# Casting the weights by halves of the partitions, and LayerNorm that writes bf16 itself, in a hybrid decoder layer

**Trace summary.** One profiled execution on the slowest core, in us unless ns is written; L12 is line 12 of the kernel. 1 busy time (PEld: TensorE's weight loads), 2 busy tenths in 40 slices (PEclk: granted clock), 3 DMA queues, 4 the chain that ended last, 5 costly groups with the idle time before them and its releaser, 6 DMA issues.

```text
span 3498.5 us, 54842 instructions; the slowest of 8 cores (3470.6 to 3498.5 us)
## 1 busy us (share of the span) xinstructions
PE 3390.9 (97%) x17445; PEld 1583.1 (45%) x17445; DVE 2383.5 (68%) x3598; ACT 1700.3 (49%) x2819; POOL 1771.2 (51%) x1707
## 2 busy tenths in 40 slices
PE   4899999999999999999999999999999999999998
PEld 2444444444444444444444444444444444444444
DVE  7766756677666776755767786858768586756555
ACT  5776676666666665666644143241423324132240
POOL 4545555565555664433447374562736546254360
PEclk9899999999999999999999999999999999999999
DMA  8968988798988889766998776858668585745332
GB/s 200 159 156 211 224 207 195 216 228 213 219 209 197 227 232 227 219 166 147 274 282 268 217 229 185 236 166 233 204 194 240 173 235 189 210 163 154 136 137 79
DMA packets 446875, 704.77 MB, mean 201 GB/s; under 512 B 258338, under 2 KB 290738, under 8 KB 445892
## 3 DMA queue, kind: packets, MB, share of 16 engines
q1 hardware_dynamic: 417636, 643.06, 63.7%
q0 software_dynamic: 28960, 58.21, 10.8%
HBM read 517.62 MB, written 168.56 MB: 196 GB/s over the span
## 4 chain that ended last, share of the span: by engine, by line
PE 88%; DMA 4%; issue 2%; DVE 2%; SPq 1%; POOL 1%; ACT 1%; DVEq 0%; POOLq 0%; ACTq 0%
PE ps L678 30%; PE ps L700 17%; PE ps L612 11%; PE ps L457 6%; PE ps L633 6%; PE ps L413 5%; PE ps L645 5%; PE ps L340 3%; PE ps L342 1%; PE ps L595 1%; DMA aoT<-x 1%; PE ps L599 1%; DMA xA<-x 1%; DMA hA<-h1b 0%; DMA h<-r_scr 0%
## 5 line engine op out<-in xcount | busy, mean ns | idle before, releaser
L678 PE MATMUL ps<-sA,wr 128*128 128x512 bf16 x3520 | 789.9, 379 | 0.0
L700 PE MATMUL ps<-wfo,gT 128*128 128x512 bf16 x2816 | 610.1, 379 | 0.0
L678 PEld LDWEIGHTS ps<-sA,wr 128*128 128x128 bf16 x3520 | 344.7, 98 | 416.8 <-issue 2.7
L612 PE MATMUL ps<-hT,ring 128*128 128x512 bf16 x2048 | 467.1, 382 | 12.0 <-ACT xB L1154 5.7
L700 PEld LDWEIGHTS ps<-wfo,gT 128*128 128x128 bf16 x2816 | 275.6, 98 | 332.2
L1170 ACT COPY tA<-ps 128x512 f32<-128x512 f32 x176 | 103.1, 586 | 623.8 <-PE ps L678 623.8
L678 PE MATMUL ps<-hA,wr 128*128 128x512 bf16 x1408 | 338.9, 383 | 11.8 <-DVE gT L1760 5.3
L2165 POOL TENSOR_TENSOR tA<-tA,tC 128x512 f32<-128x512 f32 x176 | 230.1, 1307 | 223.5 <-ACT tC L1178 223.4
L2111 POOL TENSOR_TENSOR mT<-m 128x512 bf16<-128x512 f32 x128 | 186.4, 1456 | 275.0 <-DVE m L1709 266.4
L2183 POOL TENSOR_TENSOR gT<-tC,tB 128x512 bf16<-128x512 f32 x176 | 247.1, 1404 | 136.1 <-ACT tC L1192 136.0
L612 PEld LDWEIGHTS ps<-hT,ring 128*128 128x128 bf16 x2048 | 198.0, 98 | 251.4 <-issue 26.4
(11 more groups left out here) (227 smaller groups left out, 5894.5 us busy)
## 6 DMA issues: line engine op xcount, KB each, us to landing
wr<-wfi_bf SPq DMA_DIRECT2D x352, 448.0 KB, 5.0
ring<-wgb_bf SPq DMA_DIRECT2D x128, 768.0 KB, 6.8
xA<-x SPq DMA_DIRECT2D x66, 512.0 KB, 6.9
h_scr<-xA SPq DMA_DIRECT2D x64, 512.0 KB, 6.8
h<-h_scr SPq DMA_DIRECT2D x64, 512.0 KB, 6.8
h<-r_scr POOLq DMA_DIRECT2D x64, 512.0 KB, 8.8
h_scr<-h SPq DMA_DIRECT2D x64, 512.0 KB, 5.1
hr<-h_scr SPq DMA_DIRECT2D x64, 512.0 KB, 5.9
```

Source lines behind the costliest of these rows:

```text
L612: inst = e.matmul(ps[:, b + k, :], ring[:, r, kc * 256 + k * 128:kc * 256 + (k + 1) * 128], hT[g % 3][:, kc, :], start=kc == 0, stop=kc == 7)
L678: inst = e.matmul(ps[:, b + at, :], wr[n % NW][:, c // 2, c % 2, m, :], src[:, c0 + c, :], start=k < 4 and c == 0, stop=c == 3, skip_group ...
L700: inst = e.matmul(ps[:, b + n, :], gT[j][:, h * 512 + s * 128:h * 512 + (s + 1) * 128], wfo[:, j, n * 512:(n + 1) * 512], start=j == 0, st ...
```

**Old kernel.**

| | before |
|---|---|
| median of 3 runs | 3496.85 us (3488.92 to 3532.19) |
| profiled execution, its time | 3500.01 us |
| its span, slowest core | 3498.5 us (cores 3470.6 to 3498.5) |
| TensorE busy | 3390.9 us, 97% |
| VectorE, ScalarE, GpSimd busy | 68%, 49%, 51% |
| DMA traffic of one core | 704.77 MB, mean 201 GB/s |
| granted TensorE clock of the cores | 0.990 to 0.994 |

**Reference program.**

```python
h = layer_norm(concatenate([meta, x]), ln_emb_g, ln_emb_b)        # 16 + 8192 rows of 1024
proj = h @ w_in[l]                        # hq, hf, hi, hg, aq, ak, av, gates: 5888 columns
y_hg = hgrn2_mixer(hq, hf, hi, hg, ...) @ w_branch_hg[l]          # 4 heads, chunks of 128
y_att = swa_sink_attention(aq, ak, av, sinks, pos) @ w_branch_attn[l]   # window 128
g_hg, g_att = split(sigmoid(gates), 2)
mix = (g_hg * y_hg + g_att * y_att) @ w_out[l]
h = layer_norm(ALPHA * h + mix, ln1_g[l], ln1_b[l])
a, u = split(h @ w_ffn_in[l], 2)                                   # 2 x 2816 columns
h = layer_norm(ALPHA * h + (silu(a) * u) @ w_ffn_out[l], ln2_g[l], ln2_b[l])
```

**Change tried.** Each of the weights `w_aq`, `w_v` and `w_hg` was cast in four pieces of 128 partitions by 1024 columns and now is in two of 64 partitions by 4096 columns; `w_akv` in one piece instead of four; `w_o` in four of 64 by 4096 instead of eight of 128 by 1024. The gate weights and the attention branch weights of a column block stand in one row of 2560 columns and are cast by the same four DMAs, so the eight DMAs of `ba` are gone. For tiles 0 to 8 `lnB` writes bf16 into `hbf` itself, and ScalarE's cast of those tiles is gone; what waited for `hbf` waits for `lnB`. `su_zero`, which clears `A_sb`, `EX` and `EY`, runs ahead of the four steps on the lower bounds. The lists of steps of TensorE, ScalarE, VectorE, GpSimd and SyncE are all new, over the whole program.

```diff
 def cast_order():
-    order = [("akv", k) for k in range(4)] + [("qf", 0)] + [("aq", k) for k in range(4)] + [("qf", h) for h in (1, 2, 3)]
-    order += [("v", k) for k in range(4)] + [("hg", k) for k in range(4)]
+    order = [("akv", 0), ("qf", 0), ("aq", 0), ("aq", 1)] + [("qf", h) for h in (1, 2, 3)]
+    order += [("v", 0), ("v", 1), ("hg", 0), ("hg", 1)]
     for c in range(8):
-        order += [("g", c, k) for k in range(4)] + [("ba", c)]
-    order += [("o", c) for c in range(8)]
+        order += [("g", c, k) for k in range(4)]
+    order += [("o", k) for k in range(4)]
...
         def hTp(t, b):
...
-            if new(e, "hbf", t + 1):
-                e.wait_ge(S("hbf"), t + 1)
+            if new(e, "lnB", t + 1):
+                e.wait_ge(S("lnB"), t + 1)
...
         def lnB(n):
...
             B = Bemb if n <= NREAL else B1
-            e.scalar_tensor_tensor(out=xb[p0:p1, :], in0=xb[p0:p1, :], scalar=ln_stats(n)[1][p0:p1, :], in1=B[p0:p1, :],
+            y = hbf[n % 2] if n <= 8 else xb
+            if n == 2:
+                if new(e, "pmk", 1):
+                    e.wait_ge(S("pmk"), 1)
+            elif 2 < n <= 8:
+                if new(e, "hTp", n - 2):
+                    e.wait_ge(S("hTp"), n - 2)
+            e.scalar_tensor_tensor(out=y[p0:p1, :], in0=xb[p0:p1, :], scalar=ln_stats(n)[1][p0:p1, :], in1=B[p0:p1, :],
                                    op0=ALU.mult, op1=ALU.add)._wait_ge(S("lnpow"), n + 1).then_inc(S("lnB"), 1)
...
             if kind == "akv":
-                a, b = wakv[:, 2 * k:2 * k + 2, :].rearrange("p c n -> p (c n)"), w_akv[:, k * 512:(k + 1) * 512]
+                a, b = wakv[:].rearrange("p c n -> p (c n)"), w_akv
             elif kind in ("aq", "v", "hg"):
                 dst, src = {"aq": (waq, w_aq), "v": (wv, w_v), "hg": (whg, w_hg)}[kind]
-                a, b = dst[:, 2 * k:2 * k + 2, :].rearrange("p c n -> p (c n)"), src[:, k * 1024:(k + 1) * 1024]
+                p = slice(64 * k, 64 * k + 64)
+                a, b = dst[p, :, :].rearrange("p c n -> p (c n)"), src[p, :]
             elif kind == "qf":
                 a, b = ringf[:, 2048 * k:2048 * k + 2048], w_qf[k]
             elif kind == "g":
                 p = slice(32 * w[2], 32 * w[2] + 32)
-                a, b = wgb_d[k, p, 0:2048], w_g[k, p, :]
-            elif kind == "ba":
-                a, b = wgb_d[k, :, 2560:3072], w_ba[k]
+                a, b = wgb_d[k, p, 0:2560], w_gb[k, p, :]
             elif kind == "o":
-                if new(e, "hbf", 9):
-                    e.wait_ge(S("hbf"), 9)
-                a, b = wo[:, k, :], w_o[:, k * 1024:(k + 1) * 1024]
+                if new(e, "lnB", 9):
+                    e.wait_ge(S("lnB"), 9)
+                p, c = slice(64 * (k % 2), 64 * (k % 2) + 64), k // 2
+                a, b = wo[p, 4 * c:4 * c + 4, :].rearrange("p c n -> p (c n)"), w_o[p, c * 4096:(c + 1) * 4096]
```

The start of TensorE's list, before and after:

```diff
-        mhT(6); hTp(1, 0); mkv(0); fm(0, 2); mkp(6); hTp(2, 0); hTp(3, 0); hTp(4, 0); aqkv(1, 2); qf(0, 0, 0)
-        hTp(5, 2); qkp(1, 6); fm(1, 0); qf(1, 0, 2); fm(2, 0); fy(1, 4); aqkv(2, 6); fm(3, 0); hTp(6, 2); qkp(2, 0)
+        mhT(6); mkv(0); fm(0, 2); mkp(6); hTp(1, 0); fm(1, 0); hTp(2, 2); hTp(3, 0); fm(2, 0); aqkv(1, 2); fm(3, 0)
+        hTp(4, 6); hTp(5, 0); qf(0, 0, 6); qkp(1, 0); qf(1, 0, 2); mkd(5); mv_(0); fy(1, 6); hTp(6, 2); aqkv(2, 6)
```

More of the change, by code:

```diff
@@ L337, in aqkv @@
             hold_hT(t)
-            hold_casts(e, *[("aq", k) for k in range(4)], *[("akv", k) for k in range(4)])
+            hold_casts(e, ("aq", 0), ("aq", 1), ("akv", 0))
             for c in range(8):
@@ L350, in mhT @@
                 e.wait_ge(S("fw"), 2)
-            if new(e, "hbf", 1):
-                e.wait_ge(S("hbf"), 1)
+            if new(e, "lnB", 1):
+                e.wait_ge(S("lnB"), 1)
             for c in range(8):
@@ L359, in mkv @@
             bank(e, b, "mr", 1)
-            hold_casts(e, *[("akv", k) for k in range(4)])
+            hold_casts(e, ("akv", 0))
             if new(e, "ma", 6):
@@ L420, in mv_ @@
                 e.wait_ge(S("ma"), 6)
-            hold_casts(e, *[("v", k) for k in range(4)])
+            hold_casts(e, ("v", 0), ("v", 1))
             for c in range(8):
@@ L453, in vhg @@
             hold_hT(t)
-            hold_casts(e, *[("v", k) for k in range(4)], *[("hg", k) for k in range(4)])
+            hold_casts(e, ("v", 0), ("v", 1), ("hg", 0), ("hg", 1))
             for k, w in enumerate((wv, whg)):
@@ L639, in wout @@
             bank(e, b + 1, "r", t)
-            hold_casts(e, *[("o", c) for c in range(8)])
+            hold_casts(e, *[("o", k) for k in range(4)])
             if new(e, "mT_", 8 * (g + 1) + 4):
@@ L709, in tensor @@
[L709 to L713, removed]
@@ L729, in tensor @@
[L729 to L740, removed]
@@ L884, in su_tanh @@
         def su_tanh():
[L885 to L886 removed]
+            if new(e, "md", 6):
+                e.wait_ge(S("md"), 6)
             e.activation(out=cC2[:], in_=cC2[:], func=AF.Tanh, scale=0.5).then_inc(S("ma"), 1)
         def su_ln():
[L890 to L891 removed]
+            if new(e, "md", 7):
+                e.wait_ge(S("md"), 7)
             e.activation(out=c1m[:], in_=c1m[:], func=AF.Ln).then_inc(S("ma"), 1)
         def su_exp():
[L895 to L896 removed]
+            if new(e, "md", 8):
+                e.wait_ge(S("md"), 8)
             e.activation(out=cie[:], in_=cln[:], func=AF.Exp).then_inc(S("ma"), 1)
@@ L908, in su_rows @@
                 e.wait_ge(S("ma"), 4)
-            if new(e, "md", 9):
-                e.wait_ge(S("md"), 9)
+            if new(e, "md", 5):
+                e.wait_ge(S("md"), 5)
             for i in range(2):
@@ L915, in hbf_ @@
         def hbf_(t):
-            if t == 2:
-                if new(e, "pmk", 1):
-                    e.wait_ge(S("pmk"), 1)
-            elif t > 2:
+            if t > 2:
                 if t - 2 <= NPT:
@@ L964, in lnf @@
             if n == 0:
-                if new(e, "md", 8):
-                    e.wait_ge(S("md"), 8)
+                if new(e, "md", 9):
+                    e.wait_ge(S("md"), 9)
             e.activation(out=lnb[h % 2][:], in_=th[h % 2][:, 512:1024], func=AF.Ln, scale=cC2[:, h:h + 1],
@@ L1031, in ogc @@
             if g == 1:
-                if new(e, "hbf", 4):
-                    e.wait_ge(S("hbf"), 4)
+                if new(e, "lnB", 4):
+                    e.wait_ge(S("lnB"), 4)
             e.copy(out=ogT[g % 2][:, :, s * 128:(s + 1) * 128], in_=ps[:, b, :].rearrange("p (h t) -> p h t", h=4))._wait_ge(
@@ L1151, in r @@
                     e.wait_ge(S("hs%d" % k), 16 * (m - 1))
-                if new(e, "hbf", NREAL + 1):
-                    e.wait_ge(S("hbf"), NREAL + 1)
+                if new(e, "hbf", NREAL - 8):
+                    e.wait_ge(S("hbf"), NREAL - 8)
             e.activation(out=r_[:], in_=pair(b), func=AF.Copy, scale=0.5 / ALPHA)._wait_ge(S("wout"), t).then_inc(
@@ L1429, in su_lb4 @@
         def su_lb4():
-            if new(e, "md", 7):
-                e.wait_ge(S("md"), 7)
+            if new(e, "md", 8):
+                e.wait_ge(S("md"), 8)
             raw(e.tensor_scalar(out=cC2[:], in0=cC2[:], scalar1=-0.25, scalar2=0.25, op0=ALU.mult, op1=ALU.add))
@@ L1689, in ao @@
             if g == 1:
-                if new(e, "hbf", 5):
-                    e.wait_ge(S("hbf"), 5)
+                if new(e, "lnB", 5):
+                    e.wait_ge(S("lnB"), 5)
             e.tensor_tensor(out=aoT[g % 2][:, :, s * 128:(s + 1) * 128].rearrange("p j (h q) -> p h j q", q=64),
@@ L2114, in bs @@
         def bs(h):
-            if new(e, "md", 5):
-                e.wait_ge(S("md"), 5)
+            if new(e, "md", 6):
+                e.wait_ge(S("md"), 6)
             if new(e, "wbh", 16 * (h + 2)):
@@ L2216, in gpsimd @@
-        for g in range(3, 9):
-            selY(4 * g + 4); ropeC(4 * g + 7); rsn_(4 * g + 4); selY(4 * g + 5); ropeC(4 * g + 8)
-            cast('f2', 2 * g - 2); cast('f2', 2 * g - 1); cast('fo', 2 * g - 2, 1); cast('fo', 2 * g - 2, 0)
-            fw(2 * g - 2, 0); lnpow(4 * g + 13); mT_(0, g); cast('fo', 2 * g - 1, 0); selX(4 * g + 5); selX(4 * g + 6)
-            lnpow(4 * g + 14); cast('fo', 2 * g - 1, 1); mT_(1, g); rsn_(4 * g + 5); fw(2 * g - 2, 1)
-            ropeC(4 * g + 9); mT_(2, g); fw(2 * g - 2, 2); mT_(3, g); rsn_(4 * g + 6); lnpow(4 * g + 15)
-            fw(2 * g - 2, 3); mT_(4, g); lnpow(4 * g + 16); selY(4 * g + 6); mT_(5, g); fw(2 * g - 1, 0); mT_(6, g)
-            rsn_(4 * g + 7); fw(2 * g - 1, 1); mT_(7, g); selX(4 * g + 7); ropeC(4 * g + 10); fw(2 * g - 1, 2)
-            selY(4 * g + 7); selX(4 * g + 8); fw(2 * g - 1, 3)
@@ new lines, in gpsimd @@
+        cast('qf', 3); cast('v', 0); lnpow(1); lnpow(2); lnpow(3); cast('v', 1); bs(0); lnpow(4); cast('hg', 0)
+        lnpow(5); cast('hg', 1); cast('g', 0, 0); lnpow(6); ropeC(1); cast('g', 0, 1); lnpow(7); lnpow(8); bs(1)
```

(72 more changed lines are left out.)

1092 lines of the change are left out of this document (596 added, 496 removed).

**Effect.** The kernel now needs 0.59% more time.

| | before | after |
|---|---|---|
| median | 3494.64 us (4 runs) | 3518.35 us (4 runs, 3514.0 to 3623.4) |
| ratio to before, 95% interval | | 1.0059 [1.0045, 1.0073] |
| profiled execution | 3500.01 us | 3518.63 us |
| spans of its cores | 3470.6 to 3498.5, mean 3486.5 us | 3489.9 to 3517.1, mean 3504.3 us |

The changed kernel is slower by 0.6%, some 20 us. The interval does not include 1, so this is a loss and not noise. The medians in the table are of all four runs; the ratio, and every time, ratio and mean from here on, leave out runs in which the cores of one die had a lower clock, and where few others remain their times or cores are named singly. Each ratio is to the kernel before in runs on the same chip at the same time.

A forecast was written before the change was run, and what follows sets the result against it. The prediction took TensorE to bound the kernel, with 107.6 us idle. Gains of 5 us (casts), 2 us (LayerNorm) and 1 us (ScalarE's work), with 0 for the order, made 8 us: 3496.85 to about 3489 us, range 3466 to 3508.

The forecast's parts named there:

- The bound: Whole kernel: TensorE busy for 3390.9 of 3498.5 us, so the change can win only from 107.6 us of idle time.
- I put 0 on it: Steady part, after 330 us: new order of steps can move 28.5 us of idle time either way; counted as 0.
- The time named for the other side: Steady part: new order makes TensorE wait another 28.5 us; less the 8 us gain, 3517 us; no separate chance given.
- The term for the casts: First 70 us: fewer issues and rows of 4096 columns shorten packet time somewhat; 5 us gain, a tenth of 46.7 us.
- 28.88 us for an input tile: First 70 us: time from an input tile's issue to its landing, with weights and inputs sharing the queues.
- The term for the LayerNorm: TensorE's early waits for ScalarE's cast of a LayerNorm tile: one serial cast removed, about 1 us a wait; 2 us gain.
- The further 1 us for ScalarE's unloading: Between 70 and 330 us: the f32 tile's write and eight casts leave ScalarE; 1 us gain, waits being spread out.

**Why the prediction was wrong.**

**The bound was read right.** The prediction said that TensorE's work stays as it is and that only its 107.6 us of idle time can move. TensorE's busy time is 3390.9 us before and 3391.6 after, and all but 0.7 us of the 18.6 us that the profiled span grew are idle time.

**"I put 0 on it", the term for the new order of steps, is the step that failed.** All five engines got new lists of steps, and the prediction gave them nothing, since the steady part had so little idle time to lose. The new order is the main cause of the loss: with every new form kept and the old lists put back the kernel took 1.0009 [0.9993, 1.0024] of the time before, where the changed kernel takes 1.0059 [1.0045, 1.0073]. Of the 15.7 us of idle time between these two kernels 10.4 lie in the first 330 us, where nothing was allowed for the order: with the new lists TensorE stands 16.5 us between 130 and 200 us, with the old lists and the same forms 9.4. Most of the rest lies between 330 and 1000 us, where the old lists with the new forms leave 1.8 us idle and the new lists 7.2. Both parts show in the times. With the old lists up to 321 us and the new ones behind them the kernel took 1.0041 [1.0021, 1.0062] of the time before, and the other way round 1.0071 [1.0044, 1.0098]; each has some us from the seam where its lists join.

**The time named for the other side came close by chance.** The prediction named a worse order as the strongest way to a loss, with 3517 us, and the median is 3518. But it got there by doubling the 28.5 us of idle time of the steady part, less a gain of 8 us. That stretch lost 4.0 us on the slowest core, the larger part of the loss was in the fill, and the gain was not there.

**Why the new order is worse in the fill is shown only in part.** Engines do their steps in the order of the list, so a step that waits for a late load holds all behind it, and all that the other engines need of it. In the changed kernel VectorE waited 4.86 us for input tile 11, and TensorE 6.2 us for a small step behind it. But with this step moved ahead the kernel took 1.006 of the time before, and with the casts of the output weights moved behind the gate load 1.0072; the idle time moved to the next waits. With both moves, and the load of tile 11 placed earlier in SyncE's list, it took 1.0085 [1.0062, 1.0108], but that load was issued no earlier for it, at 119.3 to 127.4 us on four cores against 122.4 to 124.4. No single step was found that carries the cost. What stays open is whether the late input tile carries it, or a few steps together.

**The term for the casts, a gain of 5 us for cheaper packets, was a loss.** The queue of the casts took 10.5% of the DMA engines' time instead of 10.8%, but kernels with these same packets have 10.4 to 11.0%, so no gain is shown. The prediction said itself that weights and inputs are in each other's way, and drew only the cheaper packets from it; its 28.88 us for an input tile is the last of the eight loaded at once. (The page has casts and input loads on two queues; what they share is the time of the 16 engines.) The number of casts under way is limited to four whatever their size, so the larger pieces put up to 4 MB of f32 ahead of the inputs where 1 MB had been. The first step on the constants started at 25.4 us instead of 11.4. With the casts alone changed it started at 18.7, TensorE was idle 5.6 us longer in the first 60 us, and the mean span of the cores was 3494.0 us against 3481.7. In the changed kernel this was not the main loss: with the small pieces of the weights of the start put back, and the new lists kept, the step was at 15.0 us and the kernel still took 1.0069 [1.0052, 1.0086]. The Trainium skill ("DMA: Bandwidth & Descriptors", section "Issuing engines are not separate DMA queues") says that transfers issued from different engines run on the same 16 DMA engines and interleave. The trace agrees: with the casts of GpSimd alone changed, the constants that SyncE loads were used 7 us later. The same page's section on bandwidth advises batching transfers to a MiB or more. Here the pieces of f32 grew from 0.25 or 0.5 to 1 MB, and no run shows a gain from it.

**The term for the LayerNorm, 2 us, had the right sign and cannot be sized alone.** The waits of the first transposes for a cast of ScalarE, 16.6 us in four, became 7.0 us for VectorE, but in a new order; in the old order they went from 17.0 us with the casts alone to 11.9 with LayerNorm and clearing added. These two additions took the mean span of the cores from 3494.0 to 3486.2 us, more than the 2 us, and how much of it is the early clearing was not separated. The further 1 us for ScalarE's unloading was not measured. All forms together brought no gain, where the sum had 8 us: in the old order their mean span is 4.5 us over the 3481.7 of the kernel before on the same chip.

**What to carry to other kernels.**

A change that comes with new lists of steps is two changes: forms and order. Run the forms with the old order before judging either. Here the order cost about 0.5%, and two thirds of its idle time came while the kernel filled, where the prediction had put nothing. A wait that stands out in a fill is not a cause until its removal has shortened the kernel; two were removed or cut here, and the idle time came back in other places. Look in the trace whether an edit did what it was made for: of two kernels here, one did not get its load issued earlier, and one, with a single cast under way, only swapped a wait for a DMA for a wait behind it. And a limit on transfers under way that counts pieces must be set again when the pieces grow.

**What the runs showed of the hardware.**

The bytes of weights issued ahead set when small loads land, and not the number of transfers. The first step that needs the constants started at 12.6 us (mean of the eight cores) with 1 MB of f32 weights issued ahead in four casts, at 21.0 and 20.9 us with 3 MB in three casts (two kernels), and at 27.5 us with 4 MB in four casts, where the order of the first loads differed too. That is 4 to 5 us for each MB of f32 more. The loads in question are of 4 to 64 KB.

The same holds for a larger load: the first gate block, 768 KB, took 15.4 us to land (mean of the eight cores) beside the four casts of the output weights, and 7.1 us with these casts moved behind it.
